# Adaptation vectors summed as rows in four column quarters of TensorE, nine weight chunks without VectorE, and separate waits for the first loads

## The diff under test

The partition sum is turned round. `mod_cols` holds, for each of 17 columns of 128 numbers (the eight pieces of either condition vector, and one of ones), a row of 32 of which only one is not zero. A window of 32 columns of it is loaded as weights, and the chunk's data, 128 columns per quarter, are streamed; the result is one row of a 32-row quarter of PSUM, at a place that the window's start chooses, and zeros in the other rows. The four quarters of a chunk go to the four 32-row quarters of a bank. DVE adds these 128x128 results up in `mod_rows`, and once per layer (twice in the first) `mod_turn` transposes `mod_rows` on TensorE and `mod_turned` adds the bias. For the nine chunks of `DIRECT` VectorE does nothing: TensorE multiplies the chunk itself, 8 x 4 matmuls. A second non-zero element in the same window gives the context's sum in the same pass, so that nothing is done twice for d 24 to 27.

At the start `consts` moves behind the seven ring chunks in SP's queue, `ident` and `ones` move to `vecs`, each load has a semaphore of its own, the sum of squares goes between the second and third chunk, and `scale_a` is made after the eight multiplications of `pre_norm`.

```diff
+DIRECT = {0, 1, 2, 3, 8, 24, 25, 26, 27}
+MOD_ENDS = [3, 11, 23, 35, 47]
...
-    out = [m] * 4 + [("ssq", 0)]
+    out = [m, m, ("ssq", 0), m, m, ("modturn", 0)]
...
+            sp.dma_start(consts[:, :], consts_d).then_inc(s.sem("consts_loaded"), 16)
...
+            def one_row(n, first):
+                return mod_cols[:, n:n + 2, :].rearrange("p a b -> p (a b)")[:, first:first + 32]
...
-                eng.wait_ge(s.sem(f"used{c % RING}"), c // RING + 1)
-                n = 8 if 24 <= d < 28 else 4
-                if n == 8:
-                    eng.wait_ge(s.sem("ctx_acc"), d - 23)
-                for q in range(n):
-                    acc = mod_acc[:, d % 2, :] if q < 4 else R[:, 512 * (d % 2):512 * (d % 2) + 512]
-                    mm(b[:, q:q + 1], acc[:, (q % 4) * P:(q % 4 + 1) * P], ones[:, 0:1],
-                       signal="product_ready" if q == n - 1 else None)
+                row = 11 - d % 12
+                if d in DIRECT:
+                    eng.wait_ge(s.sem(f"landed{c % RING}"), 16 * (c // RING + 1))
+                    w = ring[:, c % RING, :]
+                    for k in range(KT):
+                        for q in range(4):
+                            at = k * 512 + q * P
+                            mm(b[32 * q:32 * q + 32, 0:P], one_row((0 if d < 24 else KT) + k, row), w[:, at:at + P],
+                               k == 0, k == KT - 1, "product_ready" if k == KT - 1 and q == 3 else None)
+                    read.append(c)
+                else:
+                    eng.wait_ge(s.sem(f"used{c % RING}"), c // RING + 1)
+                    for q in range(4):
+                        mm(b[32 * q:32 * q + 32, 0:P], one_row(2 * KT, row), mod_acc[:, d % 2, q * P:(q + 1) * P],
+                           signal="product_ready" if q == 3 else None)
+
+            def mod_turn(i):
+                b = bank("modturn", i)
+                eng.wait_ge(*drained("mod", MOD_ENDS[i]))
+                turn(b[:, 0:P], mod_rows[:, MOD_ENDS[i] // 12 % 2, :], signal="product_ready")
...
-            eng.wait_ge(s.sem("consts_loaded"), 48)
-            for _ in range(4):
-                mod_sum()
+            eng.wait_ge(s.sem("mod_cols"), 3)
+            mod_sum()
+            mod_sum()
             col_sums("ssq", 0, SQ, "sq_ready", 0)
+            mod_sum()
+            mod_sum()
+            mod_turn(0)
...
+            mod_turn(1)
...
-            eng.dma_start(vecs[:, :], vecs_d).then_inc(s.sem("consts_loaded"), 16)
-            eng.dma_start(consts[:, :], consts_d).then_inc(s.sem("consts_loaded"), 16)
-            eng.dma_start(X, x_d).then_inc(s.sem("consts_loaded"), 16)
-            eng.wait_ge(s.sem("consts_loaded"), 48)
+            eng.dma_start(vecs[:, :], vecs_d).then_inc(s.sem("vecs_loaded"), 16)
+            eng.dma_start(X, x_d).then_inc(s.sem("x_loaded"), 16)
+            eng.wait_ge(s.sem("vecs_loaded"), 16)
...
+            for kind, (at, col) in enumerate(((0, 11), (KT, 27), (KT, 11))):
+                f(mod_cols[:, at:at + KT, col], vec("c", kind * KT, KT), ACT.Silu).then_inc(own.up("mod_cols"), 1)
...
-                ins = tt(modv[:, layer, at:at + 4], b[:, 0:4], vec("mod_b", 48 * layer + at, 4), ALU.add)
...
+                if d % 12 == 0:
+                    ins = eng.tensor_copy(rows, b)
+                else:
+                    eng.wait_ge(*drained("mod", d - 1))
+                    ins = tt(rows, rows, b, ALU.add)
...
                 while mods[1] <= d - 2:
                     mod_read()
+                if d in DIRECT:
+                    return
...
                 for k in range(KT):
                     tt(H[:, k, :], X[:, k, :], rstd[:, 0:T]).then_inc(own.up("normed"), 1)
+                flush_mods()
+                mod_turned(0)
+                stt(scale_a, modv[:, layer, 24 * half + 8:24 * half + 16], 1.0, gain, ALU.add, ALU.mult).then_inc(own.up("scale_made"), 1)
```

More of the change, by code:

```diff
@@ L83, in column_plan @@
              ("by_size", SEATS), ("room", SEATS), ("before", SEATS * SEATS), ("split_by", EXPERTS),
-             ("late", EXPERTS), ("row_no", ROWS)]
+             ("late", EXPERTS), ("row_no", ROWS), ("ident", P), ("ones", P)]
     at, out = 0, {}
@@ L228, in put @@
         c[:a.shape[0], at:at + w] = a
-    put("ident", np.eye(P, dtype=np.float32))
-    put("ones", np.ones((P, P), np.float32))
     half = 8
@@ L306, in put @@
         vec[:x.shape[0], at:at + w] = x
+    put("ident", np.eye(P, dtype=np.float32))
+    put("ones", np.ones((P, P), np.float32))
     put("c", cols(a["c"]))
@@ L435, in ffn_products @@
             out.append(("sin", SIN_AT[j]))
+        if tag and j == 7:
+            out.append(("modturn", 2 + tag))
     out.append((f"down{tag}", 0))
@@ L441, in ffn_products @@
         out.append(("mod", None))
+    if tag == 0:
+        out.append(("modturn", 2))
     out.append((f"down{tag}", 2))
@@ L490, in product_list @@
     out += [("v", 0), ("v", 1), m]
-    out += [("rope", j) for j in range(6)]
+    out += [("rope", j) for j in range(6)] + [("modturn", 1)]
     out += [("cmp_h", 0), ("cmp_h", 1)] + nsa_order()[:2] + [("cmp_o", 0), ("cmp_o", 1)]
@@ L864, in last_use, with split_end @@
                 return w
-            def split_end(name, whole, src, kt, between):
+            def split_end(name, whole, src, kt, between, early=lambda: None):
                 groups = (8 - 2 * whole) // 4
@@ L1882, in flush_mods, with mod_turned, with_bias @@
                     mod_read()
+            def mod_turned(i):
+                end = MOD_ENDS[i]
+                layer, first, last = end // 12, 4 if i == 1 else 0, end % 12 + 1
+                eng.wait_ge(product_ready, made("modturn", i))
+                b = bank_of("modturn", i)[:, 0:P].rearrange("p (q r) -> p r q", q=4)
+                def with_bias(to, at, r0, r1):
+                    bias = vec("mod_b", 48 * layer + 4 * r0, 4 * (r1 - r0))
+                    return tt(to.rearrange("p (r q) -> p r q", q=4), b[:, at + r0:at + r1, :],
+                              bias.rearrange("p (r q) -> p r q", q=4), ALU.add)
+                if layer == 2:
+                    with_bias(modx, 16, 0, 4).then_inc(own.up("dve_step"), 1)
+                with_bias(modv[:, layer, 4 * first:4 * last], 0, first, last).then_inc(own.frees("modturn", i), 1)
+                eng.wait_ge(own.sem, own.value)
+                ts(small[:, 63:64], small[:, 0:1], 1.0).then_inc(own.up("mod_done"), 1)
             def pre_norm(n, layer, half, gain):
@@ L1886, in pre_norm @@
                     eng.wait_ge(s.sem("h_ready"), 8 * n)
-                stt(scale_a, modv[:, layer, 24 * half + 8:24 * half + 16], 1.0, gain, ALU.add, ALU.mult).then_inc(own.up("dve_step"), 1)
-                eng.wait_ge(own.sem, own.value)
                 eng.wait_ge(*drained("ssq", 2 * n))
@@ L2038, in feed_forward @@
                         sin_argument(SIN_AT[j])
+                    if tag and j == 8:
+                        mod_turned(2 + tag)
                 if n_mods == 12:
```

73 lines of the change are left out of this document (36 added, 37 removed).

## What the kernel has to compute

```python
c_act = jax.nn.silu(c)
for i in range(DEPTH):
    mod = c_act @ mod_w[i] + mod_b[i]
    sh_m, sc_m, g_m, sh_f, sc_f, g_f = jnp.split(mod[:, None, :], 6, axis=-1)
    h = rms_norm(x, norm_mix_pre[i]) * (1.0 + sc_m) + sh_m
...
def ada_chunks(s, w, b, k):
    mod = s @ w[:, :k * D_MODEL] + b[:k * D_MODEL]
    return [m[:, None, :] for m in jnp.split(mod, k, axis=-1)]
...
        if ctx_live:
            mc = ada_chunks(s_ctx, ada_w[l], ada_b[l], 6 if ctx_out else 2)
            uc = hc * (1 + mc[1]) + mc[0]
```

## The kernel as it stood

| | us |
|---|---|
| median of the three runs | 2597.1 (2594.35 to 2598.57) |
| the profiled execution | 2596.1 |
| its span, first to last instruction | 2594.3 |
| PE busy | 2389.4 |
| PEld busy | 1757.9 |
| DVE busy | 798.5 |
| ACT busy | 386.5 |
| mean granted clock of TensorE | 0.973 |

### Its profile

The page is one execution under the profiler, slowest core; times in us unless marked ns, Lnnn a source line. Parts: engine busy times, 40 slices in busy tenths (PEclk is TensorE's granted clock), DMA queues, the critical chain, the costliest instruction groups (busy, mean ns, idle before and its releaser), DMA issues.

```text
span 2594.3 us, 34598 instructions
## 1 busy us (share of the span) xinstructions
PE 2389.4 (92%) x15084; PEld 1757.9 (68%) x15084; DVE 798.5 (31%) x1630; ACT 386.5 (15%) x871; POOL 0.2 (0%) x4
## 2 busy tenths in 40 slices
PE   2989999999999998998999998799988999979997
PEld 2877699889899885467888774765544445545554
DVE  5574526632956531233210333310000000000012
ACT  1121621002021002242000210200000000000002
POOL 0000000000000000000000000000000000000000
PEclk9989999999899999999999998799999999999999
DMA  9545037763657763114634300099999988999994
GB/s 405 216 192 208 2 130 265 290 256 129 262 226 292 285 266 124 71 66 154 245 145 162 114 1 0 12 427 427 424 427 428 391 302 347 427 427 426 424 386 190
DMA packets 44926, 646.57 MB, mean 249 GB/s; under 512 B 4976, under 2 KB 4976, under 8 KB 5104
## 3 DMA queue, kind: packets, MB, share of 16 engines
q1 hardware_dynamic: 43776, 636.51, 61.1%
q10 hardware_dynamic: 1008, 7.93, 0.8%
HBM read 643.37 MB, written 1.05 MB: 248 GB/s over the span
## 4 chain that ended last, share of the span: by engine, by line
PE 81%; DMA 11%; DVE 5%; ACT 2%; issue 1%; ACTq 0%; SPq 0%; DVEq 0%
PE psum L771 56%; PE psum L1064 23%; DMA ring<-in_stream 10%; DVE arena L1821 2%; ACT arena L1431 1%; DVE mod_acc L1827 1%; DMA arena<-in_x_t 1%; PE psum L775 1%; DVE TMP L2130 1%; PE psum L1019 0%; DVE TMP L1821 0%; DVE rstd L2059 0%; DVE arena L1827 0%; ACT TMP L1431 0%; DVE R L1821 0%
## 5 line engine op out<-in xcount | busy, mean ns | idle before, releaser
L771 PE MATMUL psum<-arena,ring 128*128 128x256 f32 (+2 forms) x6144 | 1178.7, 356 | 18.6 <-ACT arena L1431 16.4
L771 PEld LDWEIGHTS psum<-arena,ring 128*128 128x128 f32 (+1 forms) x6144 | 1033.5, 192 | 150.2 <-issue 33.0
L1064 PE MATMUL psum<-ring,arena 128*64 128x256 f32 (+4 forms) x6496 | 755.9, 389 | 50.8 <-DMA ring<-in_stream 41.9
L1064 PEld LDWEIGHTS psum<-ring,arena 128*64 128x64 f32 (+2 forms) x6496 | 399.9, 130 | 386.6 <-issue 226.0
L1827 DVE SCALAR_TENSOR_TENSOR mod_acc<-ring,small,mod_acc 128x512 f32<-128x512 f32 x336 | 252.6, 752 | 11.9
L1821 DVE TENSOR_TENSOR TMP<-TMP,psum 128x256 f32<-128x256 f32 (+2 forms) x56 | 27.3, 488 | 661.5 <-ACT TMP L1431 661.5
L1431 ACT ACTIVATE arena<-psum 128x512 f32<-128x512 f32 (+5 forms) x204 | 97.0, 491 | 500.6 <-PE psum L771 319.4
L1431 ACT ACTIVATE TMP<-psum 128x256 f32<-128x256 f32 (+3 forms) x74 | 35.1, 476 | 872.8 <-PE psum L1064 670.8
L771 PE MATMUL psum<-consts_sb,mod_acc 128*128 128x1 f32 x384 | 51.0, 255 | 63.5 <-DVE mod_acc L1827 57.9
L771 PEld LDWEIGHTS psum<-consts_sb,mod_acc 128*128 128x128 f32 x384 | 53.9, 209 | 66.7 <-issue 52.2
L1821 DVE TENSOR_TENSOR arena<-TMP,psum 128x512 f32<-128x512 f32 x37 | 25.4, 687 | 196.4 <-PE psum L771 193.4
(11 more groups left out here) (169 smaller groups left out, 1018.8 us busy)
## 6 DMA issues: line engine op xcount, KB each, us to landing
ring<-in_stream SPq DMA_DIRECT2D x303, 2048.0 KB, 12.9
arena<-in_tables ACTq DMA_DIRECT2D x2, 1024.0 KB, 4.8
R<-in_tables ACTq DMA_DIRECT2D x1, 1536.0 KB, 6.3
consts_sb<-in_consts ACTq DMA_DIRECT2D x1, 1310.0 KB, 17.5
arena<-in_x_t ACTq DMA_DIRECT2D x1, 1024.0 KB, 24.4
arena<-in_ctx_t ACTq DMA_DIRECT2D x1, 1024.0 KB, 4.8
out_t<-arena SPq DMA_DIRECT2D x1, 1024.0 KB, 3.9
vecs_sb<-in_vecs ACTq DMA_DIRECT2D x1, 802.5 KB, 9.9
```

Of the source, the lines that this page charges most:

```text
L771: ins = eng.matmul(out, lhsT, rhs, start=start, stop=stop)
L1064: ins = eng.matmul(out, lhsT, rhs, start=start, stop=stop)
```

## Expected

It took TensorE's time and waits as the bound. Terms -26.1 - 15.4 - 10.8 - 9.6 - 4.0 + 1.2 (four transpositions) = -64.7 took 2596.1 to 2531.4, median 2532 us; range 2519 to 2552, forecast's chance 0.62.

## Timing with the edit

New time over old: 0.9729, so faster.

The changed kernel takes 2526.39 us, the median of four runs (2522.55 to 2527.56), against 2597.16 (2594.35 to 2598.57) for the kernel before on the same chip: a ratio of 0.9729, 95% interval [0.9718, 0.9741], or 70.8 us less. The forecast was 2532. The profiled execution took 2525.8 with a span of 2524.0; PE is busy 2366.3 us (2389.4 before), PEld 1720.5, DVE 726.0, and the mean granted clock is 0.979 (0.973).

What follows compares the result with a forecast made beforehand.

Steps and rivals of the forecast that it cites:

- The start: Up to `xr`: new load order and direct chunks start `xr` at 35.5, including 0.8 for low clock; -26.1 us.
- rival C: At the start, x or ring chunk 1 lands late because the queues share otherwise than before: 2538 us, chance 0.09.
- d 8: Around chunk d 8, a direct chunk replaces the wait for VectorE, -12.5, and the clock loss behind goes, -2.9: -15.4 us.
- Second mixer: Around d 24 to 27: -7.0 from d 24 to the next product, -2.1 and -1.7 in the records behind; together -10.8 us.
- -1.7 if streaming 128 columns keeps up a clock that one-column matmuls let fall: Second mixer, the 96 records behind d 26 and 27, 22.65 us before: 1.7 us less if the clock stays up.
- Short sums: 31 sums standing alone, 0.31 us gained on each: -9.6 us (bounds -17 and +1).
- Rival B: At sums, pairs and transpositions, changes of the array's division cost their full idle: 14.6 us more, 2547, chance 0.10.
- Pairs: Four pairs of sums (4/5, 6/7, 28/29, 30/31), 1.7 to 0.7 us each: -4.0 us.
- A: TensorE's clock is low through the start and after its new gap, and still falls behind d 26/27: 2540, chance 0.11.
- D: Quarters don't overlap in direct chunks (7.0 us each) or in the 39 sums: 84 us more, 2616, slower; chance 0.03.
- E: Behind d 8, VectorE's list was the bound, so a wait remains, priced up to 4 us: 2536, chance 0.05.
- no wait of TensorE on `mod_acc`: Sign expected in the new profile: TensorE nowhere waits for VectorE's `mod_acc`, and waits under 2 us behind d 8.

Runs made afterwards that it cites:

- The three runs on the start: Changed kernel with old load order and common wait: 2537.75 us; with d 0 to 3 made by VectorE: 2539.97; kernel before with only the new loading: 2582.98.
- The second execution: The profiled execution, 2529.56 us, of the changed kernel measured again with no edit; median 2526.42 us, ratio 0.9733.
- the last version: Changed kernel with only d 0 to 3 and 25 direct, and the sums of d 7 to 11 and 27 moved later: 2519.95 us, ratio 0.9711.
- d 0 in the slow order: Changed kernel with d 0 alone computed one quarter after the other: 2527.11 us, ratio 0.9738.

## Review

### Why the prediction was right, step by step

**The start: -26.1 forecast, -26.1 measured, with one order wrong.** `vecs` came at 0.72 + 10.1 = 10.8 (forecast 11.0), x at 1.18 + 17.0 = 18.2 (18.4), the series ended at 27.2 (27.8), and the chain behind it was ready at 34.05 (34.7). In the profiled execution what ends last is not this chain but ring chunk 4, which I put at 32.9 and which came at 34.1: rival C's kind of cause at a fifth of its price. That the two ends lie so close, and that my one number fits both, is luck. The clock loss that I added is there, and larger: 16.06 us for 66 records against 14.4. Of the 27.5 us by which `xr` starts sooner (26.9 forecast), 1.3 is lost again up to the sum of d 4 (0.8 forecast). The two errors cancel, so the exact -26.1 is luck too. The three runs on the start show both halves of the gain.

**d 8: -15.4 forecast, -15.3 measured.** The wait and the clock loss went, and d 9 to 11 waited for nothing; putting the chunk back costs 12.1. The remaining 3 us are the old sum against the new (1.70 from its start to the next product's, against 0.58), a wait 0.5 longer, and the larger clock loss that the old kernel had (16.84 for 64 records, against 15.42 with the chunk put back).

**Second mixer: -10.8 forecast, -10.7 measured.** The prediction introduces this wait behind a line of 57.9 us in five pieces. The five pieces are the four at the start (32.48, 3.98, 4.30 and 4.30) and the 12.83 before d 8; the 5.46 of d 25 is listed apart, as "issue". It was VectorE's all the same, as shown above, and the sum used the right row. The step "-1.7 if streaming 128 columns keeps up a clock that one-column matmuls let fall" came true in its number, and its reason is not borne out. With the new sums the clock fell when the wait was there, and the kernel before with only its loads changed has the old one-column sums and its second group of 96 at full speed:

```profile
687.12 0.95 PE L772 MATMUL psum<-vecs_sb,mod_acc 128*128 128x1 f32 x8
...
690.61 20.97 PE L772 MATMUL psum<-arena,ring 128*128 128x256 f32 x96
```

What lowered the clock there in the profile of before (0.74 from 703 to 707 us) stays open; the one other profile with these sums does not show it.

**Short sums: -9.6 forecast; 0.33 a sum measured in a round of the first feed-forward, which for 31 would be 10.2.** A sum costs 0.44 for the 0.46 taken: 0.22 of matmuls for 0.21, and 0.22 for the 0.25 of the changes of division. Rival B, 0.80, is excluded. So the two idles of the earlier trace rows overstate what a change costs TensorE; that they were mostly the last full-width record running on, as the prediction says, is the likely reason and not shown. The Trainium skill (TensorEngine Tiling (Array Packing), Key Properties) says that a change of the tiling mode drains TensorE. The 0.22 agrees with such a cost, at a third of the 0.59 of the idles, but no run isolates it.

**Pairs: -4.0 forecast, -5.5 measured** (3.8 and 1.7). The excess of 1.8 lies before `q`: 1.3 of it at the gates' own product, 5.06 us for 32 records before and 3.79 after, since the old kernel's clock had fallen there (0.72 from 119 to 124 us). The second execution shows that such a gain may be returned as a wait for d 7.

**The rest.** From the last sum of feed-forward 1 to the end 2.5 us more went than forecast. 1.7 of it is one sum of squares of the third feed-forward, 5.38 us before and 3.69 after, for the same 16 records behind the same wait of 2.00, at a granted clock of 0.66 and 1.00. It took 5.38 in both profiles with the old sums, and among those with the new ones in that of the sums issued twice; why is open, and the forecast had nothing for it.

**The total.** The forecast of 65.1 us between the medians was too small by 4 to 6 (70.8 and 69.2 measured). Two kernels measured again agree within 2 us in their medians, so this is not the spread of single executions, though that is as large (the two profiled executions of the changed kernel are 3.8 us apart). By the table it is 1.8 before `q`, 2.5 behind the last sum of feed-forward 1, and some 1.5 in the short sums and transpositions. No term failed; the two largest pieces are clock losses of the old kernel at places that the prediction did not look at.

**The rivals.** A: the clock took its part at `xr`, and elsewhere it gave back what the forecast had for it (2.8 behind d 8, 2.0 and 1.7 in the second mixer). B: no. C: x was in time, chunk 4 1.2 us late. D: no. The run that orders the direct chunks by quarter makes it true for them alone, at 27.7 us where I had expected 47; it still ends under 2597. D's other term, short sums that don't overlap, was not run. E: VectorE is not late behind d 8, but by 0.8 to 1.3 us before d 7. The changed kernel's second profile and five of the variants show it, all with `r` and `i` at 7.14 us; its first profile, with 8.82, does not. So the sign "no wait of TensorE on `mod_acc`" held in one of the changed kernel's two profiles.

### What to carry to other kernels

Before moving work from a waiting engine's partner to the waiting engine, price it per place. Here a chunk made by TensorE costs it 1.5 us more than one made by VectorE. That is paid back at three places only: 13.6 us for the four chunks of the start, 12.1 for d 8, 7.6 for the four of the second mixer. Where the sum can be moved behind the next product, that is cheaper still. Give the first loads semaphores of their own and put what is wanted late behind what is wanted first; then look again at which transfer ends last, since the next gain at the start lies there. Small matmuls that go to separate column quarters should alternate between the quarters: here 1.9 us a chunk in place of 5.9.

### What the runs showed of the hardware

- Early in the program TensorE can be slow while its granted clock shows 1.00. In the changed kernel d 0 took 3.64 us and d 2, the same 64 records, 1.96, both in windows that show 1.00 (the third number from the end):

```profile
10.00:15.00 5.00, 3.64 (x64) 2.96 (x64) 0.36 (x3) 1.91 (x5) 0.00 (x0) 1.00 1.01 429
25.00:30.00 5.00, 3.94 (x99) 3.24 (x101) 4.57 (x15) 0.47 (x1) 0.00 (x0) 1.00 0.99 423
```

- The low clock at a given place is not a property of the kernel. The changed kernel itself shows 0.58 and 0.76 in the 4 us from 34 us on, and 8.82 and 7.14 us for the 32 records of `r` and `i`. With seven variants in which little differs there, eight of nine profiles show 0.50 to 0.76 from 34 us on, and the last version's shows 1.00. It had waited 2.18 us just before, and the kernel with d 0 in the slow order, which had waited 2.20, shows 0.58. `r` and `i` took 8.82 us in two and 7.14 in seven. That is some 1.7 us at either place.
- A chunk of adaptation weights, eight 128x512 blocks for a single output row, costs VectorE 6.0 us (0.5 for the first of its eight steps, 5.47 for the other seven) and TensorE 1.9 (132.50 to 134.39 for d 8).
